# Prompt attention spread over nine turns, with two pairs of score banks

## What was changed

A unit's work becomes eight stages at fixed turns after its start: scores at 0, maxima at 1, exponentials at 2, combination at 3, transposes at 5, their copy at 6, values at 7, copy out at 8. Units 0 to 11 start every second turn, units 12 to 15 (queries of the last tile) every third, from turn 26; the prompt attention has 44 turns. Scores of even units go to banks 0 and 1, of odd units to banks 2 and 3. Transposes go to bank 4; values go to the last quarter of bank 4, or, for the last query tile, to the start of a score bank. The combination is one pass over the weights instead of two: it leaves out the factor 1/sum of the first map, which the copy out applies as its scale.

```diff
@@ -968,6 +968,7 @@
         late = Region(nc, gain_at + 4096, small.at)
         late_neg = late.put("late_neg", [P, P], F32R)
         late_one = late.put("late_one", [P, DK], F32R)
+        inv_sum = late.put("inv_sum", [P, 4, MAPS])
         rope_tmp = small.put("rope_tmp", [P, 4, TT * 64])
         rot = small.put("rot", [P, 2, TT, 8])
         gdn_gain = small.put("gdn_gain", [P, P])
@@ -2047,18 +2048,39 @@
 
         UNITS = [(qt, h) for qt in range(4) for h in range(HEADS)]
 
+        START = [2 * u if u < 12 else 26 + 3 * (u - 12) for u in range(len(UNITS))]
+        AT_TURN = {at: u for u, at in enumerate(START)}
+        (SCORES, MAXIMUM, PROBS, COMBINE, TURN, TURNED, VALUES, OUT) = (0, 1, 2, 3, 5, 6, 7, 8)
+
+        def att_turns(stages):
+
+            for turn in range(START[-1] + OUT + 1):
+                for stage, do in stages:
+                    if turn - stage in AT_TURN:
+                        do(AT_TURN[turn - stage])
+                yield
+
+        def values_out(u):
+
+            if UNITS[u][0] < 3:
+                return psum[4][:, 3 * P:4 * P]
+            return psum[2 * ((u + 1) % 2)][:, 0:P]
+
         def att_pe(pe):
             def scores(u):
                 qt, h = UNITS[u]
                 n = P * (qt + 1)
-                if u:
-                    pe.wait_ge(N["probs"], 2 * u)
+                if u >= 2:
+                    pe.wait_ge(N["probs"], 2 * (u - 1))
+                if u >= 15:
+                    pe.wait_ge(N["pv_copied"], u - 2)
                 for m in range(MAPS):
                     rows = slice(DK * m, DK * m + DK)
-                    nc.tensor.matmul(psum[m][:, 0:n], qT[rows, h, qt * P:(qt + 1) * P],
+                    bank = psum[2 * (u % 2) + m]
+                    nc.tensor.matmul(bank[:, 0:n], qT[rows, h, qt * P:(qt + 1) * P],
                                      kTn[rows, h, 0:n], start=True, stop=False,
                                      skip_group_check=True)
-                    last = nc.tensor.matmul(psum[m][:, n - 64:n], late_neg[rows, :],
+                    last = nc.tensor.matmul(bank[:, n - 64:n], late_neg[rows, :],
                                             late_one[rows, :], start=False, stop=True,
                                             skip_group_check=True)
                 last.then_inc(N["sc_mm"], 1)
@@ -2068,82 +2090,98 @@
                 pe.wait_ge(N["pcomb"], u + 1)
                 if u:
                     pe.wait_ge(N["p_copied"], u)
+                if u >= 2:
+                    pe.wait_ge(N["pv_copied"], min(u, 12) - (u < 12))
                 for k in range(qt + 1):
-                    last = nc.tensor.transpose(psum[2][:, hc(k)], pc[:, hc(k)], ident)
+                    last = nc.tensor.transpose(psum[4][:, hc(k)], pc[:, hc(k)], ident)
                 last.then_inc(N["p_tr"], 1)
 
             def values(u):
                 qt, h = UNITS[u]
                 pe.wait_ge(N["p_copied"], u + 1)
-                if u:
+                if qt == 3:
+                    pe.wait_ge(N["probs"], 2 * min(u + 2, len(UNITS)))
+                elif u:
                     pe.wait_ge(N["pv_copied"], u)
                 for k in range(qt + 1):
-                    last = nc.tensor.matmul(psum[3][:, 0:P], pT[:, hc(k)], v_tok[:, k, hc(h)],
+                    last = nc.tensor.matmul(values_out(u), pT[:, hc(k)], v_tok[:, k, hc(h)],
                                             start=k == 0, stop=k == qt)
                 last.then_inc(N["pv_mm"], 1)
 
             pe.wait_ge(N["qkT_copied"], 13)
-            for u in range(len(UNITS) + 1):
-                if u < len(UNITS):
-                    scores(u)
+            yield from att_turns(((TURN, transposes), (VALUES, values), (SCORES, scores)))
+
+        def att_dve(dve):
+            def maximum(u):
+                n = P * (UNITS[u][0] + 1)
+                dve.wait_ge(N["sc_mm"], u + 1)
                 if u:
-                    transposes(u - 1)
-                yield
-                if u:
-                    values(u - 1)
-                yield
-
-        def att_dve(dve):
-            for u, (qt, h) in enumerate(UNITS):
-                n = P * (qt + 1)
-                dve.wait_ge(N["sc_mm"], u + 1)
-                c = 4 * u
-                both = psum_all[:, 0:2, 0:n]
-                link(dve, "att_chain", c + 1, V.tensor_reduce(soft[:, 0:2], both, AX.X, ALU.max))
+                    dve.wait_ge(N["probs"], 2 * u)
+                s = 2 * (u % 2)
+                link(dve, "att_chain", MAX_LINK[u],
+                     V.tensor_reduce(soft[:, 0:2], psum_all[:, s:s + 2, 0:n], AX.X, ALU.max))
                 V.tensor_scalar(soft[:, 2:4], soft[:, 0:2], -(DK ** -0.5), None, ALU.mult)\
                     .then_inc(N["nmax"], 1)
-                yield
+
+            def combine(u):
+                n = P * (UNITS[u][0] + 1)
+                inv = inv_sum[:, u % 4, :]
                 dve.wait_ge(N["probs"], 2 * u + 2)
-                link(dve, "att_chain", c + 2, V.reciprocal(soft[:, 6:8], soft[:, 4:6]))
-                link(dve, "att_chain", c + 3, V.tensor_tensor(soft[:, 8:9], soft[:, 7:8],
-                                                              lam[:, 7:8], ALU.mult))
-                link(dve, "att_chain", c + 4, V.tensor_scalar(pr[:, 1, 0:n], pr[:, 1, 0:n],
-                                                              soft[:, 8:9], None, ALU.mult))
+                if u >= 4:
+                    dve.wait_ge(N["pv_copied"], u - 3)
+                link(dve, "att_chain", COMBINE_LINK[u], V.reciprocal(inv, soft[:, 4:6]))
+                link(dve, "att_chain", COMBINE_LINK[u] + 1, V.scalar_tensor_tensor(
+                    soft[:, 8:9], soft[:, 4:5], inv[:, 1:2], lam[:, 7:8], ALU.mult, ALU.mult))
                 if u:
                     dve.wait_ge(N["p_tr"], u)
-                V.scalar_tensor_tensor(pc[:, 0:n], pr[:, 0, 0:n], soft[:, 6:7], pr[:, 1, 0:n],
+                V.scalar_tensor_tensor(pc[:, 0:n], pr[:, 1, 0:n], soft[:, 8:9], pr[:, 0, 0:n],
                                        ALU.mult, ALU.add).then_inc(N["pcomb"], 1)
-                dve.wait_ge(N["pcomb"], u + 1)
-                yield
-            yield
-            yield
+
+            yield from att_turns(((MAXIMUM, maximum), (COMBINE, combine)))
+
+        def links():
+
+            n, of_max, of_combine = 1, {}, {}
+            for turn in range(START[-1] + OUT + 1):
+                if turn - MAXIMUM in AT_TURN:
+                    of_max[AT_TURN[turn - MAXIMUM]] = n
+                    n += 1
+                if turn - COMBINE in AT_TURN:
+                    of_combine[AT_TURN[turn - COMBINE]] = n
+                    n += 2
+            return of_max, of_combine
+
+        MAX_LINK, COMBINE_LINK = links()
 
         def att_act(act):
-            for u in range(len(UNITS) + 1):
-                if u:
-                    qt, h = UNITS[u - 1]
-                    n = P * (qt + 1)
-                    act.wait_ge(N["p_tr"], u)
-                    if u > 1:
-                        act.wait_ge(N["pv_mm"], u - 1)
-                    nc.scalar.activation(pT[:, 0:n], psum[2][:, 0:n], ACT.Copy)\
-                        .then_inc(N["p_copied"], 1)
-                yield
-                if u < len(UNITS):
-                    n = P * (UNITS[u][0] + 1)
-                    act.wait_ge(N["nmax"], u + 1)
-                    if u:
-                        act.wait_ge(N["pcomb"], u)
-                    for m in range(MAPS):
-                        nc.scalar.activation(pr[:, m, 0:n], psum[m][:, 0:n], ACT.Exp,
-                                             bias=soft[:, 2 + m:3 + m], scale=DK ** -0.5,
-                                             accum_out=soft[:, 4 + m:5 + m])\
-                            .then_inc(N["probs"], 1)
+            def turned(u):
+                n = P * (UNITS[u][0] + 1)
+                act.wait_ge(N["p_tr"], u + 1)
                 if u:
                     act.wait_ge(N["pv_mm"], u)
-                    nc.scalar.activation(q_tok[:, qt, hc(h)], psum[3][:, 0:P], ACT.Copy)\
-                        .then_inc(N["pv_copied"], 1)
-                yield
+                nc.scalar.activation(pT[:, 0:n], psum[4][:, 0:n], ACT.Copy)\
+                    .then_inc(N["p_copied"], 1)
+
+            def probs(u):
+                n = P * (UNITS[u][0] + 1)
+                act.wait_ge(N["nmax"], u + 1)
+                if u:
+                    act.wait_ge(N["pcomb"], u)
+                for m in range(MAPS):
+                    nc.scalar.activation(pr[:, m, 0:n], psum[2 * (u % 2) + m][:, 0:n], ACT.Exp,
+                                         bias=soft[:, 2 + m:3 + m], scale=DK ** -0.5,
+                                         accum_out=soft[:, 4 + m:5 + m])\
+                        .then_inc(N["probs"], 1)
+
+            def out(u):
+                qt, h = UNITS[u]
+                act.wait_ge(N["pv_mm"], u + 1)
+                if u < 11:
```

(7 more changed lines are left out.)

## The program it belongs to

```python
def diff_attention(q, k, v, mask, lam):
    s = jnp.einsum('bqhmd,bshmd->bhmqs', q, k) * (DIFF_DK ** -0.5)   # 2 maps m, d = 64
    s = jnp.where(mask, s, -jnp.inf)          # prompt: frames see their own and earlier chunks of 64
    p = jax.nn.softmax(s, axis=-1)
    p = p[:, :, 0] - lam * p[:, :, 1]
    return jnp.einsum('bhqs,bshv->bqhv', p, v)                        # v: 128 wide
```

## The kernel as it stood

| what | value |
|---|---|
| median of the timed runs | 1472.61 us |
| profiled execution: its time, its span | 1474.93 us, 1473.1 us |
| TensorE busy in the span | 1379.8 us (94%) |
| VectorE, ScalarE, GpSimd busy | 913.1, 665.3, 360.2 us |
| chain of work that ended last | TensorE 85%, VectorE 9%, ScalarE 2%, issue 2%, DMA 1% |
| exponentials of the prompt attention (line 2138) | first at 774.0 us, last at 867.5 us |
| mean granted TensorE clock | 0.979 |

### Profiler output for the unedited kernel

One profiled execution on the slowest core, in us unless ns is written; L12 is line 12 of the kernel. 1 busy time (PEld: TensorE's weight loads), 2 busy tenths in 40 slices (PEclk: granted clock), 3 DMA queues, 4 the chain that ended last, 5 costly groups with the idle time before them and its releaser, 6 DMA issues.

```text
span 1473.1 us, 24357 instructions
## 1 busy us (share of the span) xinstructions
PE 1379.8 (94%) x8677; PEld 1246.2 (85%) x8677; DVE 913.1 (62%) x1493; ACT 665.3 (45%) x1251; POOL 360.2 (24%) x240
## 2 busy tenths in 40 slices
PE   5999999999997999999987878779999999999999
PEld 4999999988786998787876766468999999998787
DVE  4977777644446776647557766644787777754444
ACT  5555555533334553533354332442555555543333
POOL 1555555400000000212121321000455555520000
PEclk9999999999998999999999999889999999999999
DMA  5232222270101422111022025580122222235000
GB/s 172 87 90 87 85 86 87 90 287 0 29 0 34 142 67 90 34 53 49 10 76 84 1 77 190 197 293 2 58 79 86 84 86 86 86 116 205 19 17 36
DMA packets 139255, 127.27 MB, mean 86 GB/s; under 512 B 3782, under 2 KB 107846, under 8 KB 139197
## 3 DMA queue, kind: packets, MB, share of 16 engines
q1 hardware_dynamic: 136684, 117.15, 24.8%
q0 software_dynamic: 2512, 9.34, 1.8%
HBM read 115.83 MB, written 10.39 MB: 86 GB/s over the span
## 4 chain that ended last, share of the span: by engine, by line
PE 85%; DVE 9%; ACT 2%; issue 2%; DMA 1%; POOL 0%; SPq 0%; DVEq 0%; ACTq 0%
PE psum_all L943 23%; PE psum_all L944 23%; PE psum_all L945 22%; PE psum_all L953 6%; PE psum_all L1807 2%; PE psum_all L1820 1%; PE psum_all L513 1%; DMA K_c<-cache_k 1%; ACT pr L2138 1%; PE psum_all L1923 1%; DMA x_tok<-x_prompt 1%; PE psum_all L1812 1%; DVE x_norm L463 0%; PE psum_all L2184 0%; DVE pc L2114 0%
## 5 line engine op out<-in xcount | busy, mean ns | idle before, releaser
L943 PE MATMUL psum_all<-hw_hi,gu_op 128*128 128x320 f32 x1200 | 373.4, 311 | 3.9 <-DVE gu_op L580 3.9
L944 PE MATMUL psum_all<-hw_lo,gu_op 128*128 128x320 f32 x1200 | 371.7, 310 | 0.0
L945 PE MATMUL psum_all<-hw_hi,gu_op 128*128 128x320 f32 x1200 | 369.1, 308 | 0.0
L943 PEld LDWEIGHTS psum_all<-hw_hi,gu_op 128*128 128x128 f32 x1200 | 226.8, 189 | 4.8 <-DVE gu_op L580 4.3
L945 PEld LDWEIGHTS psum_all<-hw_hi,gu_op 128*128 128x128 f32 x1200 | 226.7, 189 | 0.0
L944 PEld LDWEIGHTS psum_all<-hw_lo,gu_op 128*128 128x128 f32 x1200 | 226.4, 189 | 0.0
L828 POOL TENSOR_TENSOR w_sum<-raw_gu 128x512 f32<-128x512 f32 x80 | 141.2, 1765 | 224.9 <-DVE gu_op L595 219.1
L595 DVE TENSOR_TENSOR gu_op<-w_sum,gu_op 128x512 fp32r<-128x512 f32 x160 | 160.6, 1005 | 56.5 <-ACT gu_op L591 51.4
L943 PE MATMUL psum_all<-wd_hi,a_hi 128*128 128x512 f32 x440 | 171.4, 390 | 1.7 <-DVE x_tok L961 1.7
L616 DVE TENSOR_TENSOR a_lo<-aT,a_hi 128x640 fp32r<-128x640 f32 x88 | 72.6, 825 | 160.4 <-ACT a_hi L608 160.4
L945 PE MATMUL psum_all<-wd_hi,a_lo 128*128 128x512 f32 x440 | 171.2, 389 | 0.0
(11 more groups left out here) (363 smaller groups left out, 2476.5 us busy)
## 6 DMA issues: line engine op xcount, KB each, us to landing
raw_gu<-ffn_w_gu SPq DMA_DIRECT2D x80, 512.0 KB, 4.6
wd<-ffn_w_down SPq DMA_DIRECT2D x2, 4096.0 KB, 21.1
raw_b<-w_in SPq DMA_DIRECT2D x8, 1024.0 KB, 5.3
K_c<-cache_k SPq DMA_DIRECT2D x8, 1024.0 KB, 8.7
V_c<-cache_v SPq DMA_DIRECT2D x8, 1024.0 KB, 5.5
wd<-ffn_w_down SPq DMA_DIRECT2D x2, 3584.0 KB, 12.3
raw_cv<-w_in SPq DMA_DIRECT2D x13, 512.0 KB, 4.0
wd<-ffn_w_down SPq DMA_DIRECT2D x6, 1024.0 KB, 5.1
```

Of the source, the lines that this page charges most:

```text
L943: nc.tensor.matmul(out, lhs_hi, rhs_hi, start=start, stop=False, skip_group_check=True)
L944: nc.tensor.matmul(out, lhs_hi, rhs_lo, start=False, stop=False, skip_group_check=True)
L945: return nc.tensor.matmul(out, lhs_lo, rhs_hi, start=False, stop=stop, skip_group_check=True)
```

## Timing with the edit

Change in run time: +0.74%.

The kernel after took 1481.25 us (median of 5 runs, 1480.01 to 1482.03), the kernel before 1470.94 us (5 runs, 1468.67 to 1473.03). The ratio is 1.0074 with a 95% interval of 1.0054 to 1.0094: 10.3 us slower. The prediction was 1468 us, faster, with a range up to 1481.

A forecast was written before the change was run, and what follows sets the result against it. TensorE was taken to bound the kernel as a whole, but the turns its attention stage; the stretches there summed to 197 against 202.1 us, a gain of 5, giving 1468 us, range 1457 to 1481.

The forecast's parts named there:

- The first 24 turns: Turns 0 to 23: 67.3 to about 60 us, as the transposes' 7.6 us wait goes and the clock should rise.
- The next ten turns: Turns 24 to 33 of the prompt attention: 32.6 to about 27 us, since units now start every third turn.
- The ten added turns: Turns 34 to 43: delta levels took 20.4 us beside cache work, about 20 beside the last units.
- the streams' turns: The streams' eight turns, after turn 43: 33.8 to about 32 us.
- The lone cache turns: Leftover cache turns: 27 took 48.0 us; 36 at 1.48 each are 53, put at 58 with some waiting.
- The way to the other side: Attention stage: delta chain paces turns, first four stretches unchanged, 36 cache turns take 64 us, near 1489; slower had chance 0.23.

## Review

### Why the prediction was wrong: the prompt turns gained too little to pay for the turns that ran alone

**The main cause of the loss.** The attention and the delta rule are stepped together, one turn each. Ten more turns of prompt attention use up ten delta turns, so the last 35 cache turns, and not the last 25, run without a partner: they took 61.1 us instead of 47.9, 13.2 more. In the other traces this stretch took 45.8 us with 25 such turns, 52.1 with 30, and 60.5 to 62.6 with 35. A lone cache turn is a chain from engine to engine with TensorE busy 42.6 of 61.1 us. Ten turns with delta work beside the cache work filled TensorE for 19.7 of 22.4 us. With the delta rule held on ten late prompt turns, and everything else as in the changed kernel, the time fell from 1481.25 to 1474.0 us: 7.2 of the 10.3 us lost.

**Why the forecast missed it.** The forecast knew of the ten turns and put them at 10 us. It set against them a gain of 15 us, 154 to 139, in the four stretches ahead of the lone turns: turns 0 to 23, 24 to 33, the ten added turns, and the delta turns of the streams. They gained 6.5. So 8.6 of the 11.8 us between the forecast change of the stage (5 us less) and the measured one (6.7 more) are gains that did not come, and 3.2 are lone cache turns that cost more.

**The terms of the sum.** The forecast was 197 us for the stretch from the first prompt score to the end of the cache attention; it took 208.7.

- *The first 24 turns, 67.3 to 60 us.* This is the step that failed most: they took 64.6 us. The reason given was that TensorE's 7.6 us wait of the transposes on the combined weights would go and the clock rise. The wait did go, but only 2.3 us of it stood in these turns; the other 5.4 stood in the next ten. And waits for VectorE's delta results grew, from 2.7 to 5.8 us for the update of the level matrix and from 2.5 to 3.8 for the first solve matrix. The 67.3 that the forecast started from was partly a lower clock, 0.90: the same instructions took 64.8 us in another trace with a clock of 0.97. The changed kernel took 64.6 us at 0.95 and 65.1 in a second trace at 0.90. So at like clocks the change brought between 0.2 and 2.2 us here, though it had put off 16 of 373 matmuls. VectorE's two attention jobs now stand in the same turn ahead of its delta step. Moving one of them to the other turn cut the wait for the level matrix, 7.3 us in turns 0 to 33, to 2.6. But 8.2 us of waiting for the weights came back and the kernel stayed within 1.5 us: that bundling is where the wait sits, but undoing it does not bring the time.
- *The next ten turns, 32.6 to 27 us.* They took 30.3 (34.0 before, with the bounds cut at the turn): a gain of 3.7, two thirds of what was forecast. It is work put off: TensorE was busy 3.9 us less, and idle 7.7 us against 7.5. The longest wait changed its name only, from 3.8 us for the combined weights to 5.4 for the scaled keys, and in both kernels it follows one VectorE instruction that was stretched to 3.4 or 4.4 us while GpSimd worked.
- *The ten added turns, 20, and the streams' turns, 32.* Right: 20.9 and 31.8.
- *The lone cache turns, 58 us.* The step was right in kind, and mis-sized: the added ones were put at 10 us and cost 13.2. The count had been 27 and 36 for what are 25 and 35, and the 8.16 us load of the key cache was taken off as if it would not come back: the price per turn, 1.48, was too low against 47.9/25 = 1.92. TensorE waited 2.5 us for those loads before and 3.4 after, so by these waits they account for 0.9 of the 13.2. No run changed the loads, so that they are not the cause is argued and not tested.

The way to the other side that was named, that the delta chain and not the attention paces the turns, was close for the first 24 turns: 64.6 and 65.1 us, where the instructions of before took 64.8 and 67.3. It went too far in also leaving turns 24 to 43 without a gain.

**The parts of the change apart.** The one-pass combination, put into the old schedule alone, took 1466.93 us against 1470.95 before: 4.0 us faster. If it gains the same in the new schedule, that schedule costs 14.3 us. Of these, 7.2 come back when ten delta turns are held for the cache stage. The other 7.1 remain even then. By the traces, the prompt attention took 99.6 us in that kernel against 94.1 with the combination alone: 2.7 more in the first 24 turns, where the waits for delta results have grown, and 2.8 more in the ten delta turns after them, which carry ten more attention turns (35.1 us against 32.3). The cache attention took 99.3 us against 98.4. The split rests on one trace of each.

The length of the schedule was also tried by itself: the old kernel with ten empty attention turns took 1497.18 us, 26 us more, with 60.5 us for the 35 lone cache turns. So no new wait or bank is needed for a loss.

### What to carry to other kernels

Where two chains of work are stepped together, count the turns in which each runs alone, before and after: lengthening one chain for better pipelining takes filling from whatever stands at the end. Price a lone turn by the stage that is left alone: a prompt turn whose operands come from an earlier turn cost 0.48 us alone, a cache turn that waits within the turn 1.32. And a wait that goes from one row of an engine's list is a gain only if no other row grows: here the wait of 7.6 us went, and TensorE's idle time in those turns rose from 20.7 to 24.0 us. Before such a wait is counted as a gain, look in which stretch it stands: 5.4 of the 7.6 us stood outside the stretch that was to gain them.

### What the runs showed of the hardware

A VectorE instruction that is usually short stretched while GpSimd worked. In the kernel after, the combination of 512 columns took 4.37 us where it took 0.75 at 863.58 us. The timeline (start, duration, engine, line) of that stretch:

```profile
850.86 4.37 DVE L2137 SCALAR_TENSOR_TENSOR pc<-pr,soft 128x512 f32<-128x512 f32 x1
851.64 1.05 POOL L1741 TENSOR_TENSOR kbg<-tok,gates 128x512 f32<-128x512 f32 x1
852.64 1.04 POOL L1742 TENSOR_TENSOR tok<-tok,gates 128x512 f32<-128x512 f32 x1
853.63 1.04 POOL L1743 TENSOR_TENSOR kd<-tok,gates 128x512 f32<-128x512 f32 x1
```

The combination ended 0.6 us after the last of the three. In the kernel before it was a one-column multiplication that took 3.40 us at this place, instead of 0.16. Each of the eight traces of this case has one such instruction there, of 3.05 to 4.38 us, so the time is lost whichever instruction stands there. The Trainium skill, page "GPSIMD Engine Reference", section "1. Specifications", says that GpSimd shares its interfaces to SBUF, the on-chip memory, with VectorE, and contends with VectorE instructions that have two SBUF inputs or run in what it calls a 2-port perf mode. The instructions of 4.37 and 3.40 us agree: both have two inputs in SBUF. But in the kernels with units every second turn and with the delta held, it was a scaling of two columns, with one input and a constant, that took 3.05 us instead of 0.17; whether that one ran in such a mode, the traces do not show. Some 60 us earlier in the kernel after, the same three GpSimd instructions stretched two VectorE instructions of two inputs less, to 0.99 and 1.52 us from 0.68. No run here moved GpSimd's work, so the sharing itself is not shown.

Delta work by itself did not hold TensorE's clock. In ten turns with no attention beside it, TensorE was busy 18.25 of 28.5 us and was granted 0.59 of full speed on average, so mostly the lower level of 1.2 GHz; it had been idle 3.18 us just before the first matmul of that stretch. With cache work beside it (19.73 of 22.4 us busy) the clock was 1.00. Ten delta turns alone thus took 6.1 us longer than ten delta turns and ten cache turns together. The Trainium skill, page "TensorE: Matmul & The Clock Gate", section "What's actually happening", says that the clock is gated by how busy the engine has lately been; these two stretches agree.
